# Chains of squares on Pool for the norms inside projections, fewer matmuls against ONES, and block 4's pairs on DVE

**Trace summary.** One profiled execution on the slowest core, in us unless ns is written; L12 is line 12 of the kernel. 1 busy time (PEld: TensorE's weight loads), 2 busy tenths in 40 slices (PEclk: granted clock), 3 DMA queues, 4 the chain that ended last, 5 costly groups with the idle time before them and its releaser, 6 DMA issues.

```text
span 825.3 us, 13394 instructions; the slowest of 8 cores (821.6 to 825.3 us)
## 1 busy us (share of the span) xinstructions
PE 794.5 (96%) x4140; PEld 774.1 (94%) x4140; DVE 565.5 (69%) x840; ACT 358.1 (43%) x593; POOL 313.2 (38%) x414
## 2 busy tenths in 40 slices
PE   6899999999999999999999999999999999999994
PEld 4799999999999999999999998999999999999983
DVE  3788866877746774677654766785886886677465
ACT  3823244645104551454545555225552142355464
POOL 3121124344313441244433675225254154255452
PEclk9999999999999999999999999999999999999997
DMA  9862536162453236333617135883485946646434
GB/s 266 244 190 87 144 91 155 50 205 102 154 185 103 77 90 191 103 103 104 193 63 213 34 89 169 278 259 122 138 236 169 357 131 191 192 161 216 137 110 166
DMA packets 36068, 129.33 MB, mean 157 GB/s; under 512 B 4224, under 2 KB 6912, under 8 KB 35232
## 3 DMA queue, kind: packets, MB, share of 16 engines
q0 software_dynamic: 30928, 107.38, 42.6%
q1 hardware_dynamic: 5072, 21.10, 7.7%
HBM read 119.44 MB, written 9.88 MB: 157 GB/s over the span
## 4 chain that ended last, share of the span: by engine, by line
PE 85%; DVE 5%; DMA 3%; issue 2%; ACT 2%; POOL 1%; DVEq 0%; ACTq 0%; POOLq 0%; SPq 0%
PE PS L318 85%; DMA WS<-wst 2%; DVE H L176 2%; DMA R<-xT 2%; DVE SCR L176 1%; DVE R L173 1%; DVE SCR L173 1%; ACT SCR L170 1%; ACT PS L170 1%; DVE R L176 0%; ACT H L170 0%; POOL R L173 0%; POOL HSU L180 0%; DVE GB L173 0%; ACT RS L170 0%
## 5 line engine op out<-in xcount | busy, mean ns | idle before, releaser
L318 PE MATMUL PS<-H,WS 128*128 128x418 f32 (+3 forms) x2720 | 529.6, 352 | 6.3 <-ACT SCR L170 2.0
L318 PEld LDWEIGHTS PS<-H,WS 128*128 128x128 f32 x2720 | 509.6, 189 | 16.4 <-issue 10.4
L176 DVE SCALAR_TENSOR_TENSOR SCR<-PS,VEC,SCR 128x832 f32<-128x832 f32 (+3 forms) x288 | 247.4, 873 | 74.9 <-ACT SCR L170 58.5
L318 PE MATMUL PS<-GB,WS 128*128 128x416 f32 (+1 forms) x1280 | 253.1, 350 | 2.7 <-DVE SCR L176 2.2
L318 PEld LDWEIGHTS PS<-GB,WS 128*128 128x128 f32 x1280 | 238.1, 188 | 6.0 <-issue 4.4
L173 POOL TENSOR_TENSOR GB<-SCR 128x832 fp32r<-128x832 f32 (+3 forms) x72 | 112.2, 1558 | 202.4 <-DVE SCR L176 194.6
L170 ACT ACTIVATE SCR<-PS,VEC 128x832 f32<-128x832 f32 (+3 forms) x144 | 125.4, 875 | 116.7 <-PE PS L318 116.4
L285 POOL DMA_DIRECT2D WS<-wst x204 | 111.8, 552 | 163.6 <-PE PS L318 143.4
L173 DVE TENSOR_TENSOR R<-PS,R 128x416 f32<-128x416 f32 (+3 forms) x128 | 84.1, 690 | 61.5 <-PE PS L318 60.7
L176 DVE SCALAR_TENSOR_TENSOR H<-R,VEC,PS 128x416 fp32r<-128x416 f32 (+1 forms) x80 | 47.8, 637 | 34.0 <-ACT PS L170 34.0
L170 ACT ACTIVATE SCR<-SCR 128x832 f32<-128x832 f32 (+4 forms) x76 | 52.9, 699 | 41.8 <-DVE SCR L176 41.7
(11 more groups left out here) (65 smaller groups left out, 278.8 us busy)
## 6 DMA issues: line engine op xcount, KB each, us to landing
WS<-wst POOLq DMA_DIRECT2D x188, 512.0 KB, 5.3
yT<-R SPq DMA_DIRECT2D x4, 1664.0 KB, 7.8
WS<-wst POOLq DMA_DIRECT2D x16, 384.0 KB, 3.9
R<-xT SPq DMA_DIRECT2D x2, 1664.0 KB, 11.0
R<-xT SPq DMA_DIRECT2D x6, 416.0 KB, 7.7
R<-xT SPq DMA_DIRECT2D x3, 832.0 KB, 11.8
GB<-pT POOLq DMA_DIRECT2D x5, 416.0 KB, 5.0
SCR<-xT SPq DMA_DIRECT2D x1, 1664.0 KB, 11.9
```

The lines of the kernel that those rows point to most:

```text
L176: P.op("dve", (lambda e: e.scalar_tensor_tensor(out=out, in0=in0, scalar=scalar, in1=in1, op0=op0, op1=op1)), r=r, w=w)
L318: ins = e.matmul(o, l, m, start=st, stop=sp)
```

**Timings so far.**

| what | before |
|---|---|
| time, median of 2 runs | 826.92 us |
| the profiled execution's own time | 826.85 us |
| its span on the slowest core | 825.3 us |
| PE busy | 794.5 us (96%), 4140 matmuls |
| PEld (weight load) busy | 774.1 us (94%) |
| DVE busy | 565.5 us (69%) |
| ACT busy | 358.1 us (43%) |
| POOL busy | 313.2 us (38%) |
| chain that ended last, by engine | PE 85%, DVE 5%, DMA 3%, issue 2%, ACT 2%, POOL 1% |
| granted TensorE clock, by core | 0.992 to 0.996 |

**Computes.**

```python
def rmsnorm(x, g):
    y = x * lax.rsqrt(jnp.mean(x * x, axis=-1, keepdims=True) + EPS)
    return y * g

def layer(r, p, ...):                    # D_MODEL 1024, D_FF 2816, PLE_DIM 256
    h = rmsnorm(r, g_mix)
    proj = h @ w_in                      # columns u | B | C | h
    y_pool = pool_mix(u, ...)            # trailing means over 2/4/8/16 rows, then a 128x128 matmul per group
    y_conv = bg * causal_dwconv(cg * hv)
    r = r + concat(y_pool, y_conv) @ w_out
    h2 = rmsnorm(r, g_ffn)
    a, v = split(causal_dwconv(h2 @ w_up))
    r = r + (silu(a) * v) @ w_down
    gate = sigmoid(rmsnorm(r, g_ple) @ w_ple_gate)
    return r + gate * (p @ w_ple_proj)
# and a last rmsnorm(r, g_final)
```

**Patch.**

`Norm` gets `chain`: the squares of the first `chain` chunks are added one after the other into the first one's buffer, on the engine given, and only the sum goes to a matmul with ONES. In the mixing and the down projection every norm has a chain on Pool: of 8 where the norm closes in the next block of the same projection, of 5 in the last block, whose chunks 5, 6 and 7 go to PE one by one (before: pairs on Pool, 3 or, in the last block of the down projection, 2). A norm with a chain gets no matmul inside its own block. The closing moves from step 3 to step 6 of the next block's first matmuls, and the applications to after its chunks 0 to 4. Block 3's early norm has a chain of 8 on Pool, block 4's has four pairs on DVE, both before without pairs. The gate blocks 0 to 2 pair their last two squares too, on DVE, so that four matmuls stay of five.

```diff
--- before.py
+++ after.py
@@ -351,8 +351,9 @@
 
 
         class Norm:
-            def __init__(self, b, sq, alt=(), src=None, pairs=0, eng=None):
+            def __init__(self, b, sq, alt=(), src=None, pairs=0, eng=None, chain=0):
                 self.pairs = pairs
+                self.chain = chain
                 self.eng = eng
                 self.src = src or (lambda k: (Rb(b, k), rkey(b, k)))
                 self.b = b
@@ -373,22 +374,36 @@
                 else:
                     act(ap, x, AF.Square, r=[xk], w=[key])
                 self.done_sq.append((ap, key))
-                if k >= 2 * self.pairs:
+                if k < self.chain:
+
+                    a0, k0 = self.done_sq[0]
+                    if k:
+                        tt(a0, a0, ap, ALU.add, r=[k0, key], w=[k0], eng=self.eng)
+                    if k == self.chain - 1:
+                        self.pend.append((a0, k0))
+                elif k >= 2 * self.pairs:
                     self.pend.append((ap, key))
                 elif k % 2 and self.eng:
                     self.pair(k // 2)
+
+            def pair_last(self):
+                if self.pairs == 4:
+                    self.pair(3, "dve")
 
             def pair(self, m, eng=None):
                 (a0, k0), (a1, k1) = self.done_sq[2 * m:2 * m + 2]
                 tt(a0, a0, a1, ALU.add, r=[k0, k1], w=[k0], eng=eng or self.eng)
                 self.pend.append((a0, k0))
+
+            def total(self):
+                return 8 - self.pairs - (self.chain - 1 if self.chain else 0)
 
             def mm(self, n=1):
                 for _ in range(n):
                     if not self.pend:
                         return
                     ap, key = self.pend.pop(0)
-                    st, sp = self.cnt == 0, self.cnt == 7 - self.pairs
+                    st, sp = self.cnt == 0, self.cnt == self.total() - 1
                     self.cnt += 1
                     pe_run([(PS[:, self.bank, 0:BN[self.b]], ONES[:, :], ap, st, sp)],
                            [key, "ONES"], [("ps", self.bank)])
@@ -400,7 +415,7 @@
 
             def close(self, func, dst):
                 self.mm(8)
-                assert self.cnt == 8 - self.pairs
+                assert self.cnt == self.total()
                 self.rs, self.rk = dst
                 act(self.rs, PS[:, self.bank, 0:BN[self.b]], func, r=[("ps", self.bank), "EPSV"],
                     w=[self.rk], bias=EPSV[:, 0:1], scale=1.0 / 1024.0)
@@ -443,7 +458,8 @@
             return f
 
         def sq_spare(k):
-            kk, o = 6 + k % 2, k // 2 % 3
+            q = k if k < 6 else k - 5
+            kk, o = 6 + q % 2, q // 2
             return GB[:, kk, o * BW:o * BW + BW], ("GB", kk, o)
 
         def apply_h(nm, gcol, k):
@@ -713,7 +729,7 @@
                     mm(bk, S, wlhs(units[oc], nk), rhs, rk, nk, [wkey(units[oc])])
                 add_r(S, bk, oc)
                 norm.square(oc)
-                if oc > kout + 1:
+                if oc > kout + 1 and not norm.chain:
                     norm.mm()
                 run(hooks.get(oc, ()))
                 if last:
@@ -722,9 +738,9 @@
         def spread(nm, gcol):
 
             hk = {}
-            for oc, ks in ((-1, (0, 1, 2)), (1, (3, 4)), (2, (5,)), (3, (6, 7))):
+            for oc, ks in ((0, (0,)), (1, (1, 2)), (2, (3, 4)), (3, (5, 6)), (4, (7,))):
                 hk[oc] = [lambda k=k: apply_h(nm, gcol, k) for k in ks]
-            return hk, {3: [nm.finish]}
+            return hk, {6: [nm.finish]}
 
         def up(j, S, ws, post=(), mid=(), pre=(), steps=False):
             n = BN[S[0]]
@@ -784,7 +800,7 @@
 
             S = (b,)
             n = BN[b]
-            nm = Norm(b, sq_G(GSLOT[b]), pairs=0 if b == LASTB else 3)
+            nm = Norm(b, sq_G(GSLOT[b]), pairs=0 if b == LASTB else 4 if b < 3 else 3)
             for oc in range(8):
                 final = b == LASTB and oc == 7
                 bg = banks(1)
@@ -812,7 +828,7 @@
                    r=[rkey(b, oc), ("scr", T)], w=[rkey(b, oc)], eng="dve" if final else "pool")
                 if oc:
                     nm.square(oc - 1)
-                if oc in (3, 5, 7) and oc // 2 - 1 < nm.pairs:
+                if oc in (3, 5, 7) and nm.pairs:
                     nm.pair(oc // 2 - 1, "dve")
                 if nm.pairs and oc in (5, 7):
                     nm.mm()
@@ -962,7 +978,7 @@
             wo = [take() for _ in range(8)]
             prev = None
             for bi, b in enumerate(blks):
-                nm = Norm(b, sq_H(b), pairs=3, eng='pool')
+                nm = Norm(b, sq_H(b), chain=5 if bi == len(blks) - 1 else 8, eng='pool')
                 hk, brk = spread(prev, GF) if prev is not None else ({}, None)
                 if prev is None:
                     for i, (S_, g) in enumerate(rest):
@@ -1001,10 +1017,10 @@
                 if t == 0 and pi == 0:
                     hk = {0: [state_bases], 1: [lambda: x_in(3, 11)]}
                 if t == 0 and pi == 1:
-                    nrm["n1", 3] = n3 = Norm(3, sq_spare)
+                    nrm["n1", 3] = n3 = Norm(3, sq_spare, chain=8, eng='pool')
                     hk[0] = [lambda k=k: n3.square(k) for k in range(4)]
-                    hk[1] = [lambda: n3.mm(4)] + [lambda k=k: n3.square(k) for k in range(4, 8)]
-                    hk[2] = [lambda: n3.finish(True)]
+                    hk[1] = [lambda k=k: n3.square(k) for k in range(4, 8)]
+                    hk[3] = [lambda: n3.finish(True)]
                 if t == 1 and pi == 0:
                     for i, nm in enumerate(nrm["y"][1:]):
                         hk[2 * i] = ys(nm, (0, 1, 2, 3))
@@ -1019,11 +1035,11 @@
                       w=[("scr", i) for i in X4S])
             prev = None
             for bi, b in enumerate(blks):
-                nm = Norm(b, sq_H(b), pairs=2 if bi == len(blks) - 1 else 3, eng='pool')
+                nm = Norm(b, sq_H(b), chain=5 if bi == len(blks) - 1 else 8, eng='pool')
                 hk, brk = spread(prev, GP) if prev is not None else ({}, None)
                 if t == 0 and bi:
                     if bi == 1:
-                        nrm["n1", 4] = n4 = Norm(4, sq_G(0), src=x4_src)
+                        nrm["n1", 4] = n4 = Norm(4, sq_G(0), src=x4_src, pairs=4, eng='dve')
                     for q in range(4):
                         hk.setdefault(4 + q, []).append(lambda k=4 * bi - 4 + q: n4.square(k))
                     if bi == 2:
@@ -1067,7 +1083,7 @@
                             hk[i].append(q.pop(0))
                 else:
                     fp = fin
-                    hk[0] += [lambda fp=fp: fp.square(7)]
+                    hk[0] += [lambda fp=fp: seq_do(lambda: fp.square(7), fp.pair_last)]
                     if t == 0:
                         hk[2] += [fp.copy]
                         nrm.setdefault("y", []).append(fp)
@@ -1091,6 +1107,7 @@
                 y0, fl = nrm["y"][0], fin
                 kept["scr"].difference_update(X4S)
                 fl.square(7)
+                fl.pair_last()
                 n4, y1 = nrm["n1", 4], nrm["y"][1]
                 run(applies(apply_h, n4, GM, range(8)))
                 late = {3: [lambda: fl.mm(8), y0.finish_copied, y1.finish_copied, lambda: fl.finish(True)],
```

**Outcome.** The edit cost 2.5% of the run time.

| | before | after |
|---|---|---|
| time, median | 826.26 us (10 runs, 825.3 to 827.6) | 846.84 us (12 runs, 846.1 to 902.5) |
| ratio | | 1.0246, 95% interval 1.0235 to 1.0257 |
| span of the cores in the profiled execution | 821.6 to 825.3 us | 833.7 to 844.5 us |
| granted TensorE clock in it, by core | 0.992 to 0.996 | 0.955 to 0.989 |
| matmuls | 4140 | 4096 |

The kernel is 2.5% slower, where 0.8% faster was forecast. In every execution whose cores are listed (13 of 13) at least one pair of cores shows a lower granted clock than the rest and ends some 10 us later, so this belongs to the changed kernel and is in its time.

A forecast was written before the change was run, and what follows sets the result against it. The prediction took TensorE (PE) to bound the kernel where the change acts, busy 794.5 of 825.3 us. It summed 826.9 - 8.4 (fewer matmuls) + 1.5 (late chains) = 820.0 us, range 816.0 to 826.0.

The forecast's parts named there:

- The gain of fewer matmuls: Matmuls against ONES, 120 down to 76: 44 fewer at 0.19 us of weight load slot each take 8.4 us off PE's path.
- 39 forecast: Pool does about 37 more adds of 1.06 us, some 39 us, off the path if chains end before PE asks.
- The rival that the prediction named: In-order Pool holds up most of eleven chains' closings, about 1.5 us each, 16 us: 835 us; slower by over 2%: 0.02.
- chains that end even later: Second block of tile 0, twice: DVE shared by adds and applications, chains of eight end 5 to 7 us after; 1.5 us.
- a race between Pool's chain and PE's step: Next block's start: PE asks for the chain's sum after seven of eight steps, 5.3 us into that block.
- The step that failed outright: Block 4's pairs on DVE and the shorter pair tails were claimed to move nothing on the path; no time charged.

**Why the prediction was wrong.**

The main cause of the slower time is that small additions on DVE were put, in its fixed order, ahead of work that PE waits for. On a core that stays clear of the lower clock PE waits 33.5 us in all where it waited 20.1, and the core ends 10.0 us later (834.0 against 824.0 us). The same additions bring the second half of the loss, a lower granted clock on some of the cores. With block 4's early norm made plain again and the gate blocks back at three pairs, and all else of the change kept, the kernel took 829.4 us instead of 846.8. With nothing but the fourth gate pair added to the kernel before, it took 844.2 us against 826.0. The prediction had given a time over 2% slower a chance of 0.02.

**The gain of fewer matmuls was right.** The sum said 44 matmuls against ONES of 0.19 us each, 8.4 us. The count is 4096 against 4140. Measured in two kernels that differ by 37 of these matmuls (the late closing alone, 836.0 us; the late closing with the chains, 829.4 us), the gain is 6.6 us, where 37 x 0.19 gives 7.0. The two kernels' waits differ too, so this bears the price out and isn't a measurement of it alone.

**Pool was right too.** Its busy time grew by 40 us (39 forecast) and it stayed off the path: in the changed kernel PE waits for Pool 2.5 us in all on an undisturbed core. The rival that the prediction named, Pool holding up the closings for 835 us, was not the loss; that undisturbed cores now end at 833 to 836 us is chance. Pool would have been the loss with the early closing: chains closed at step 3 made PE wait 13.3 us for Pool.

**The late closing was mis-sized.** The norm's closing moves from step 3 to step 6 of the next block's first matmuls, and the prediction charged 1.5 us for chains that end even later. Alone, without any chain, it took the kernel from 826.1 to 836.0 us, some 9.9 us. The move was costed as a race between Pool's chain and PE's step, and that race is nearly won. What was left out is DVE's order: with the closing at step 3, three applications run while PE still makes the first four chunks; with the closing at step 6 all eight lie between the residual adds, so adds, squares and sums come late (in the trace PE waits for a sum on Pool, Pool for a square on ACT, ACT for an add on DVE), and PE waits for them at the end of a block or for a PSUM bank at the start of the next. Each projection with more than one block loses by that: 3.3 us and 3.0 us in tile 0, 1.2 us in tile 1's mixing projection, and 1.3 us from there to the end. Chains and late closing together end 3.4 us above the kernel before (829.4 against 826.0 us), instead of 7 us below.

**The step that failed outright** was the sentence that block 4's pairs on DVE and the shorter pair tails move nothing on the path. Counted by DVE's busy share (69%) they are nothing. But each pair waits for ACT's square, and DVE runs nothing past it. Block 4's pairs stood ahead of the last residual adds of a down projection block and made a wait of 2.4 us one of 4.9 us; with them undisturbed cores took 832.7 to 836.2 us, without them 827.4 to 832.2 us. The fourth pair of the last gate block stood ahead of block 4's eight applications, waited 1.75 us for ACT, and made PE's wait at the start of tile 1 one of 3.3 us instead of 1.6; without it undisturbed cores took 823.7 to 828.2 us. Added alone to the kernel before, where that wait is 2.0 us, it made it 4.1.

**The clock was no part of the prediction.** The kernel before has, as a rule, a granted clock of 0.99 or more on every core. In the profiled execution of the changed kernel PE waits 4.9 us in tile 0's down projection, and some 10 us later four of eight cores show 0.81, between the levels of 1.2 and 2.4 GHz, for about 160 us; they end at 843.4 to 844.5 us, the others at 833.7 to 835.1. That is the second half of the loss, and the slowest core sets the time.

The edits that bring it are shown by counts of executions in which some core has a mean clock of 0.96 or less: 2 of 28 in the kernel before, 1 of 4 with the late closing alone, 2 of 8 in the changed kernel with both DVE parts put back; 13 of 13 in the changed kernel, 4 of 4 in it with block 4's norm plain, 4 of 4 in the kernel before with four gate pairs, and 3 of 4 in the kernel before with block 4's pairs. In the changed kernel either part seems enough: there the 0.81 begins at block 4's place, and putting back block 4's pairs alone did not move the time (846.7 us), so the prices of the two don't add. The changed kernel with the gate pairs alone put back was not run.

How these additions bring it stays open. The kernels that have it nearly always are those whose mid-kernel waits of PE grew to 2.9 us or more, and in their traces it mostly begins some 10 us after such a wait. But that isn't shown to be the cause: cores 6 and 7 of the kernel before with four gate pairs waited 4.2 us and went back to 1.00, cores 0 to 3 of the changed kernel waited 4.9 us and did so too, and with block 4's norm plain two cores fell after a wait of 0.75 us and two others within the first 20 us. Why one pair of cores falls and another in the same execution doesn't is open as well.

In order, by measured times: 826.1, late closing 836.0, chains with it 829.4, the fourth gate pair 846.7, block 4's pairs 846.8 us. On undisturbed cores the same steps are 821.6 to 825.3, 830.9 to 834.6, 823.7 to 828.2, 827.4 to 832.2 and 832.7 to 836.2 us.

**What to carry to other kernels.**

Price an added instruction by what stands behind it in its engine's order and by what it waits for itself, not by the engine's busy share: three adds of 0.59 us, the last of which waited 1.75 us for another engine, cost 18 us here, some 3 us of it on every core and the rest on cores at a lower clock. Before moving a step later, look at which idle time its followers ran in (here DVE's, while PE filled four banks), since the same work in a busy stretch delays everything after it. And look at granted clock and span of every core first: a loss on all cores and a loss on some are two causes, and undoing one of two edits that each bring the second may show nothing until the other is gone. Count in how many executions a loss comes, since the kernel before had this one too, in 2 of 28.

**What was not expected of the hardware.**

Cores go to a granted clock of 0.81 in pairs (0 and 1, 2 and 3, and so on). In the traces of the changed kernel, of the kernel before with four gate pairs and of the changed kernel with early closing, all 16 such cores fell some 10 us after PE restarted from a wait of 3.4 to 4.9 us and came back after about 160 us; on core 0 of the second PE was busy without a gap then. It need not be so: with block 4's norm plain in the changed kernel, four cores did this, two fell near 697 us after a wait of 0.75 us, and two stayed at 0.81 for some 285 us, from about 20 to 305 us. A lower clock right at the restart is no sign of it: core 4 of the kernel before shows 0.74 from 516 to 520 us, after its wait of 2.0 us, and 1.00 from 520 us on. In the same stretch of the same execution a core at 0.81 made 286 matmuls in 60 us (210 ns each) and one at 1.00 made 318 (189 ns): 11% more time per matmul, less than the clock alone would say, and at 1.00 the pace equals the weight load's mean in the page before (188 to 189 ns). Before core 6 of the changed kernel fell, it and core 3 had both run matmuls without a gap at 1.00 from 160 to 375 us.

The Trainium skill, page "TensorE: Matmul & The Clock Gate", section "Seeing it yourself", tells of a peak-current limiter that takes a whole die to 13/16 of 2.4 GHz (1.95 GHz) once three of its cores run dense matmuls, and holds it while the load lasts. The level agrees with the 0.81 of these traces; that it takes a whole die, that dense matmuls on all cores are enough, and that it lasts as long as the load do not: the kernel before runs on eight cores at 0.992 to 0.996, in the kernel before with four gate pairs two cores of a die (4 and 5) fell while the other two (6 and 7) kept 1.00, and on core 0 the clock came back under load.
